# Two layers' mixers with their pieces in another order

**Profile.** How to read it: one execution, slowest core, us unless ns; L and a number is a source line. 1 busy time by engine, 2 the same in 40 slices (tenths; PEclk the granted TensorE clock), 3 DMA queues, 4 the chain that set the end, 5 groups by cost and what they waited for, 6 DMA issues and landing times.

```text
span 1619.0 us, 19723 instructions
## 1 busy us (share of the span) xinstructions
PE 1530.0 (95%) x7058; PEld 1173.1 (72%) x7058; DVE 1164.3 (72%) x1222; ACT 916.9 (57%) x791; POOL 70.7 (4%) x113
## 2 busy tenths in 40 slices
PE   6888879999998788999999999999999999999998
PEld 3455448888656545788888888888888888888886
DVE  1364555444445355789888888888889888889998
ACT  1213234443232322677877877777877877777774
POOL 1610000000001000100000000000000000000200
PEclk9999999999997697899999999999999999999999
DMA  9969978865786275799999999999999999999994
GB/s 360 324 195 415 365 258 269 268 200 186 257 276 194 91 268 201 285 383 369 388 373 384 385 375 375 383 376 373 385 377 378 379 380 379 377 381 365 390 403 157
DMA packets 192825, 523.26 MB, mean 323 GB/s; under 512 B 10880, under 2 KB 71456, under 8 KB 187656
## 3 DMA queue, kind: packets, MB, share of 16 engines
q1 hardware_dynamic: 167440, 493.39, 82.7%
q0 software_dynamic: 7024, 18.63, 3.5%
q10 hardware_dynamic: 18312, 10.60, 2.2%
HBM read 505.50 MB, written 17.08 MB: 323 GB/s over the span
## 4 chain that ended last, share of the span: by engine, by line
PE 81%; DVE 9%; ACT 5%; issue 3%; DMA 3%; SPq 0%; DVEq 0%; ACTq 0%
PE PS L605 21%; PE PS L607 20%; PE PS L606 20%; PE PS L720 5%; PE PS L611 4%; DVE parts L2049 2%; PE PS L935 2%; DMA ring<-in_ada_w 2%; PE PS L686 1%; PE PS L734 1%; ACT parts L1442 1%; PE PS L750 1%; ACT arena L1279 1%; DMA ring<-in_w_in 1%; PE PS L625 1%
## 5 line engine op out<-in xcount | busy, mean ns | idle before, releaser
L2049 DVE TENSOR_TENSOR parts<-ring,parts 128x2048 fp32r<-128x2048 f32 x336 | 765.5, 2290 | 103.7 <-ACT parts L1442 101.1
L1442 ACT ACTIVATE parts<-ring 128x2048 fp32r<-128x2048 f32 x336 | 644.2, 1920 | 218.4 <-PE PS L607 218.4
L605 PE MATMUL PS<-parts 128*128 128x512 f32 x1608 | 634.4, 395 | 8.4 <-DVE parts L1688 4.1
L607 PE MATMUL PS<-parts 128*128 128x512 f32 x1608 | 627.9, 390 | 0.0
L606 PE MATMUL PS<-parts 128*128 128x512 f32 x1608 | 627.4, 390 | 0.0
L605 PEld LDWEIGHTS PS<-parts 128*128 128x128 f32 x1608 | 302.4, 188 | 76.5 <-DVE parts L2049 9.3
L607 PEld LDWEIGHTS PS<-parts 128*128 128x128 f32 x1608 | 302.3, 188 | 64.5
L606 PEld LDWEIGHTS PS<-parts 128*128 128x128 f32 x1608 | 302.6, 188 | 61.8 <-issue 0.2
L1602 DVE TENSOR_TENSOR parts<-ring,parts 128x2048 fp32r<-128x2048 f32 x33 | 75.5, 2289 | 52.4 <-PE PS L607 49.6
L720 PE MATMUL PS<-ring,xnT 128*128 128x420 f32 (+1 forms) x240 | 91.6, 532 | 0.0
L1220 ACT ACTIVATE parts<-ring 128x2048 fp32r<-128x2048 f32 x33 | 63.0, 1915 | 29.8 <-PE PS L607 29.8
(11 more groups left out here) (314 smaller groups left out, 939.4 us busy)
## 6 DMA issues: line engine op xcount, KB each, us to landing
ring<-in_moe_w SPq DMA_DIRECT2D x336, 1024.0 KB, 6.9
ring<-in_ada_w SPq DMA_DIRECT2D x40, 1024.0 KB, 9.6
ring<-in_w_in SPq DMA_DIRECT2D x32, 840.0 KB, 11.6
ring<-in_ffn_w SPq DMA_DIRECT2D x44, 512.0 KB, 5.4
ring<-in_w_out SPq DMA_DIRECT2D x16, 1024.0 KB, 8.0
ring<-in_ffn_w SPq DMA_DIRECT2D x11, 1024.0 KB, 4.8
expert_rows<-zeros ACTq DMA_DIRECT2D x17, 512.0 KB, 4.9
ring<-in_ada_w SPq DMA_DIRECT2D x16, 512.0 KB, 11.4
```

Of the source, the lines that this page charges most:

```text
L605: mm(out, s_hi, m_hi, start=start, stop=False)
L607: return mm(out, s_lo, m_hi, start=False, stop=stop)
L1442: A(w_hi(j), slot(n), ACT.Copy).then_inc(hi_ready, 1)
L2049: TT(w_lo(j, 3), slot(W0 + j), w_hi(j).bitcast(f32), ALU.subtract).then_inc(split_done, 1)
```

**Timings so far.**

| | us |
|---|---|
| median of 3 runs | 1622.07 |
| range of the runs | 1617.94 to 1623.02 |
| span of the profiled execution | 1619.0 |
| TensorE busy, matmuls | 1530.0 (95%) |
| VectorE busy | 1164.3 (72%) |
| ScalarE busy | 916.9 (57%) |

**Task.**

```python
def block(x, cvec, l, ctx):
    mod = silu(cvec) @ ada_w[l] + ada_b[l]                  # 1024 x 6144 weights: the modulation
    sh1, sc1, g1, sh2, sc2, g2 = split(mod, 6)
    o, new = token_mixer(rms_norm(x, norm1_g[l]) * (1 + sc1) + sh1, lw, ctx)
    x = x + g1 * o
    return x + g2 * channel(rms_norm(x, norm2_g[l]) * (1 + sc2) + sh2, l), new

def token_mixer(xn, lw, ctx):
    aq, ak, av, bq, bk, bv, bo, bg, cq, ckv, ckr = split(xn @ lw['w_in'])
    oa = ...    # A: attention, 6 heads, rms_norm of q and k, sink logits; latent also reads a cache
    ob = ...    # B: mLSTM in both directions, 4 heads, with a norm and a gate behind it
    oc = ...    # C: latent attention, low-rank q and kv, 6 heads; latent also reads a cache
    return concatenate([oa, ob, oc]) @ lw['w_out'], new

def channel(xn, l):   # l = 0: dense SwiGLU of 2816; l = 1: the two best of 8 SwiGLU experts of 3584
```

**Change tried.** The two strings of tokens per layer become one, with the same tokens in another order; nothing else differs.

```diff
-PHASE_1 = {0: """
-A0 i1 A0 i1 A0 i1 A0 B0 i1 B0 i1 n1 B0 i1 i1 B0 B0 t0 i1 C0 t0 i1 C0 t0 i1 C0 a a a a a C0 g1 a C0 a a C0 a C0
+ORDER = {0: """
+i1 i1 A0 A0 A0 i1 A0 B0 i1 B0 i1 i1 n1 B0 i1 B0 B0 t0 t0 i1 C0 t0 a C0 i1 C0 a a a a i1 C0 g1 a C0 a C0 a C0
+a A1 l1 a A1 a a A1 c1 o0 a a A1 B1 a B1 a B1 a o0 B1 B1 a a C1 t1 C1 t1 t1 C1 a o0 a o0 a a a C1 a C1 a o0
+C1 r0 r0 a C1
 """, 1: """
-A0 i1 A0 i1 A0 i1 A0 B0 i1 B0 i1 n1 B0 i1 B0 B0 t0 i1 C0 t0 t0 i1 C0 i1 C0 i1 A1 A1 C0 g1 C0 l1 c1 A1 C0 A1 C0
+A0 i1 A0 i1 A0 A0 B0 B0 i1 B0 i1 B0 i1 i1 n1 B0 t0 i1 C0 t0 t0 i1 C0 i1 C0 i1 c1 A1 C0 A1 C0 g1 l1 C0 A1 C0
+A1 o0 B1 a B1 a B1 a B1 o0 B1 a C1 t1 C1 t1 t1 C1 o0 a a o0 C1 a C1 a o0 r0 r0 C1 a C1
 """}
-PHASE_2 = {0: """
-A1 l1 a A1 a c1 a a A1 a A1 B1 a B1 a B1 a o0 o0 B1 B1 a C1 t1 a C1 t1 t1 a C1 o0 a o0 a a C1 a C1 a a o0 C1 r0 r0 a C1
-""", 1: """
-a B1 a B1 a B1 o0 o0 B1 B1 a C1 t1 C1 t1 t1 a C1 o0 a o0 C1 a C1 a o0 C1 r0 r0 a C1
-"""}
-PLAN = [(PHASE_1[l] + PHASE_2[l]).split() for l in range(2)]
+PLAN = [ORDER[l].split() for l in range(2)]
```

**Effect.** Faster: a run takes 0.53% less time than it did.

The kernel takes 1612.71 us (median of 7 runs, 1609.34 to 1618.29) against 1623.02 us before (7 runs, 1617.94 to 1623.68): ratio 0.9947, 95% interval 0.9934 to 0.9961. That is some 9 us faster, inside the range and close to the 1613.5 us forecast. The sum hides two misses, though.

| stretch | before, us | after, us |
|---|---|---|
| up to layer 0's first mixer piece | 65.25 | 66.52 |
| layer 0's mixer, up to the first matmul of the dense part | 160.31 | 171.04 |
| dense part and what follows, up to A0 of layer 1 | 238.16 | 238.42 |
| layer 1's mixer and routing, up to the gather of rows | 186.56 | 163.12 |
| experts to the end | 968.72 | 968.70 |

What follows compares the result with a forecast made beforehand. TensorE, fed by the other engines, bounds both mixers through its gaps and the clock after them. Layer 1: -4.3 - 2 + 2.3 - 2 - 3.5 + 1 = -8.5 us; layer 0 even: 1613.5 us, range 1604 to 1623.

Steps and rivals of the forecast that it cites:

- Layer 1, the failed size: the clock: Layer 1: 2 us gained behind the closed waits in B0; the 20 us at granted clock 0.66 stay low for the most part.
- Layer 1, the front: Layer 1's B0: 4.3 us from two closed waits, 2 us from the clock, some 2.3 us lost to pairs.
- waits of 2.53 and 1.79 us: Layer 1, B0's fourth and fifth pieces waiting for VectorE's norms of stream 1: both gaps go, 4.3 us.
- two pairs of pieces back to back: Layer 1, A0 A0 and B0 B0 now adjacent: cost some 2.3 us.
- Layer 1, the rest: Layer 1 behind the front: C0's scores gain 2 us, o0's first unit 3.5, the residual r0 costs about 1.
- the wait of 3.66 us: Layer 1, ahead of o0's first unit: its transposes stand three pieces of B1 earlier, so 3.5 us go.
- a copy would come ahead of A1's exponentials: Layer 1, ScalarE's copy for C0's scores: coming earlier is worth 2 of the 3.71 us wait.
- The microsecond that the earlier residual was to cost: Layer 1, residual r0 now ahead of C1's sixth piece: delays a copy by about 1 us.
- Layer 0, the failed step: Layer 0's mixer: about breaks even, 3 us lost in A0 against 3 us won on DMA waits.
- a gap in A0: Layer 0, A0 loses the 3.09 us projection unit between scores and transposes, where only 0.84 was idle: +3 us.
- projection units among the modulation chunks thin out the waits for DMA: Layer 0, projection units among the chunks: DMA waits, one of them 1.62 us, shrink, worth 3 us.
- its way to a slower end: Layer 0's new 4 us gap in A0 drops the clock, layer 1's pairs cost what n1 gave: 1628 us.

**Why the prediction was right in sum and wrong in its parts.**

**The main cause.** The kernel got faster by some 9 us (ratio 0.9947) because layer 1's new order keeps TensorE busier, at a higher granted clock and with fewer waits: with layer 1's list alone new it took 1605.4 us against 1622.9, 17.5 us less. In the profiled execution its mixer was 17.3 us shorter, 10.4 of them because the same matmuls ran faster (129.4 us of busy time against 139.8) and 6.9 because TensorE stood idle less. Layer 0's new order gives more than half of that back: with its list alone new the kernel took 1633.0 us, 10.1 us more. The forecast was 8.5 us of gain and 0 of loss. The two misses, 9 us of gain and 10 of loss, nearly cancelled, and by that luck 1612.7 us stand beside 1613.5.

**Layer 1, the failed size: the clock.** The prediction read that some 20 us of A1 and C0 (stream 1's first and stream 0's third head group) ran at a granted clock of 0.66, where 1 is the full clock, and said that they would stay low, since no modulation chunk fills them; it gave 2 us for the clock in all. With layer 1's list alone new the faster matmuls were worth 10.4 us. In the profile of the whole change the granted clock is 0.80 and 0.86 in the windows from 520 to 560 us, against 0.67 and 0.66. What the low clock costs there was measured by itself: with the old order kept and 29 matmuls of no use put behind pieces after which TensorE waits, the granted clock in the two windows went to 1.00 and 0.92 and the kernel took 1614.6 us against 1622.0, 7.4 us less. So the busy time of a stretch at low clock should have been priced as a gain to be had, not as a given. The Trainium skill, in TensorE: Matmul & The Clock Gate, section Part 1: The HAM clock gate, says of the clock: "the default state is throttled, and activity releases the throttle." The run with useless matmuls agrees, with 0.67 against 1.00.

**Layer 1, the front.** Moving the norms of stream 1 behind B0's fourth piece was to close waits of 2.53 and 1.79 us and give 2 us by the clock, and two pairs of pieces back to back were to cost 2.3: 4.0 us. With this part alone the kernel took 1619.5 us against 1622.9, ratio 0.9969 (0.9955 to 0.9983), so the sum holds. Its terms came out otherwise. The two waits are gone, and the pairs opened only 1.0 us (0.69 and 0.33). B0's product with v, which ran behind the second wait, fell from 3.68 to 1.90 us, but in that execution a projection unit behind the pairs took 4.57 us instead of 3.09: up to A1's transposes of keys the clock gave 0.7 us there and 3.6 in the execution of the whole change, where 2 were forecast.

**Layer 1, the rest.** That o0's transposes (of stream 0's output projection), three pieces earlier, would end the wait of 3.66 us ahead of its first unit came true: the unit starts without a wait. That a copy would come ahead of A1's exponentials, and so release C0's scores sooner, did too (3.71 to 0.89 us), but the next wait in C0 and A1 became 6.09 us. Idle time of A1 and C0 together fell only from 9.1 to 8.1 us, where 2 were forecast. The microsecond that the earlier residual was to cost did not show: from C1's transposes of its weights to the product are 2.6 us before and after. In sum the forecast had 6.5 us less waiting, and the measured 6.9 is near it; the term that was mis-sized is the clock. Against the kernel with the front alone new, the whole new list took 13.9 us off the mixer in the profiled executions, 10.8 of busy time and 3.0 of idle time. The clock of one list is not the same in each execution: in two executions of the new list the stretch from A1's last transposes of keys to C1's first piece was 10.5 and 15.1 us shorter than before, at a granted clock of 0.64 and of 0.80 in the 20 us from 520 us.

**Layer 0, the failed step.** It was to break even: 3 us lost to a gap in A0 (stream 0's first head group), 3 won because projection units among the modulation chunks thin out the waits for DMA. The gap came, 3.88 us instead of 0.84. But behind it the clock fell, too: transposes of 0.87 us took 1.54, and the projection unit behind them 3.80 us instead of 3.09. Up to C0's first piece, with the same work done, the stretch grew by 6.6 us. Putting back A0's order alone took back some 4 us of 10.1. The gain did not come: between C0's first piece and A1's, DMA waits fell only from 5.0 to 3.4 us. One chunk fewer now stood between C0's scores and its transposes, where TensorE waits 3.08 us for ScalarE's exponentials, against 0.59 before, and the transposes take 1.54 us instead of 0.87. With A0's order put back, TensorE's idle time up to the dense part was 18.8 us, as before the change, and its busy time 154.1 us instead of 141.5; the kernel still took 1628.9 us, 6.0 us more than before. So that rest is in the main a lower clock, as far as the one profiled execution shows. Putting back the order up to C0's last piece took back all of the loss (1621.5 us, ratio 0.9995, 0.9982 to 1.0007), so the new order from A1 on is neutral. Which of the moves between B0 and C0 lowers the clock was not tried. The prediction had named A0's gap and its clock, as its way to a slower end; it only counted them out of its sum.

**What to carry to other kernels.**

When pieces are rearranged, give each short wait of TensorE two prices: the wait, and the lower clock of the work behind it; the second can be the larger. Where a stretch shows a low granted clock, fill its waits with some harmless matmuls before rearranging anything: that tells at once what the clock is worth. And test the parts of a rearrangement apart: here one half of a change that gains 9 us is a loss of 10 us, and without it the kernel takes 1605.4 us.

**What the hardware showed that was not expected.**

Extra work made a kernel faster: 29 matmuls of some 0.24 us each (ten of them, 20 records in the profile, took 2.40 us), in waits, took 7.4 us off. Before the change TensorE's clock was low behind waits of only 2.53 and 1.79 us (work of 1.90 us took 3.68 there). And one list of pieces does not always get the same clock: layer 0's old list took 28.4 to 33.3 us from C0's first piece to A1's transposes of cached keys in five executions, and the runs of one kernel spread by 2 to 11 us.
